# All 22 row pairs of a feed-forward as seven products on the unnormalized h, with the norm's factor multiplied into the finished rows

### What is the reference?

```python
def rmsnorm(x, g):
    y = xf * lax.rsqrt(jnp.mean(xf * xf, -1, keepdims=True) + EPS)
    return (y * g.astype(jnp.float32)).astype(x.dtype)

def conv_ffn(x, buf, W):
    u = rmsnorm(x, W['g_ffn']) @ W['w_ffn_up']          # 1024 -> 2 * 2816
    ext = jnp.concatenate([buf, u], 1)
    c = W['b_conv'] + sum(ext[:, j:j + L] * W['w_conv'][j] for j in range(CONV_W))
    a = jax.nn.silu(c[..., :D_FF]) * c[..., D_FF:]
    return a @ W['w_ffn_down'], ext[:, -(CONV_W - 1):]
```

### Which lines change?

All 22 pairs go through the seven products (PLAIN = 0). They use h as it is; only the operands T1 to T4 are prepared. The row of squares' sums that the norm's factor is made of is multiplied out behind the third product. When the quarters of a row are complete, a new step `normalized` multiplies the row in SBUF by the factor; the taps, and the rows kept for the convolution's state, wait for it. Some buffers lie elsewhere, and the third and fourth quarter of the first down weights are loaded when the last but one product of the up projection is done.

```diff
-    mean, scratch, root, acc = m.packed[:, 0:NT], m.packed[:, NT:2 * NT], at(44600, NT), at(45688, NT)
+    mean, scratch, root, acc = at(24184, NT), m.packed[:, 816:816 + NT], m.packed[:, 1504:1504 + NT], at(45688, NT)
...
-    PLAIN = 2
-    KH = KF // 2
+    PLAIN, ROW_STEPS = 0, 9
+    KH, ROWS_DONE = KF // 2, ROW_STEPS * KF
     FFN_PRODUCTS, QUARTERS, DOWN_PAIRS = 7 * (KF - PLAIN), 6, KD // 2
-    A11, A12, A21, A22 = (at(base, KH * P) for base in (12664, 12664 + KH * P, 12664 + 2 * KH * P, 3936))
-    down_s = at(17016, 4, KH * P)
+    A11, A12, A21, A22 = (at(base, KH * P) for base in (21368, 21368 + KH * P, 12664, 3936))
+    down_s = at(12664 + KH * P, 4, KH * P)
     act_t1, act_t2, act_t4 = at(40248, KH, HALF), at(43240, KH, HALF), \
         m.oa[:, :, :].rearrange("p k t -> p (k t)")[:, 0:KH * HALF].rearrange("p (k t) -> p k t", t=HALF)
     act_t3 = act_a[:, 0:KH, HALF:NT]
-    B11, B21, B22, T3, T1, T2, T4 = range(7)
+    h11, h12, h21, h22 = h[:, 0:4, 0:HALF], h[:, 0:4, HALF:NT], h[:, 4:8, 0:HALF], h[:, 4:8, HALF:NT]
+    T1, T2, T3, T4 = range(4)
     S1, S2, S3, S4 = range(4)
-    halved, summed_w = at(17016, 7, 4, HALF), at(3936, 2, 4, 4 * P)
+    halved, summed_w = at(17016, 4, 4, HALF), at(3936, 2, 4, 4 * P)
...
-        return 7 * (g // 7) + (2, 1, 2, 3, 5, 6, 7)[g % 7]
+        return ROW_STEPS * (g // 7) + (2, 1, 2, 3, 5, 6, 8)[g % 7]
...
+            if i == 0:
+                sp.wait_ge(product_full, FFN_PRODUCTS - 1)
             load_quarter(i, A21, 2, 2)
-            if i == 0:
-                sp.wait_ge(product_full, FFN_PRODUCTS - 7)
             load_quarter(i, A22, 3, 2)
...
-        for f in range(PLAIN - 1):
-            first_taps(f)
-            gated(f)
-        for f in range(PLAIN, KF):
+        take_first(0)
+        for f in range(1, KF):
             first_taps(f - 1)
             take_first(f)
             gated(f - 1)
...
-        for t in range(2 * PLAIN):
-            first = (lambda k: pe.wait_ge(h_ready, KD + k + 1)) if t == 0 else None
-            tile(T_UP + t, [(N_UP + t, 0, 8)], of_h, cut=LO, ready=first)
-            if t == 0:
-                pe.wait_ge(summed, 2 * (KD - 1))
-                pe.wait_ge(mt_act, UNITS)
-                pe.wait_ge(mt_dve, UNITS)
-                sums(acc, 4)
+
+        def row_sums():
+            pe.wait_ge(summed, 2 * (KD - 1))
+            pe.wait_ge(acc_out[1], out_count(T_UP - 1))
+            sums(acc, 2)
 
         def product(f, i, w, rhs):
             g = 7 * (f - PLAIN) + i
@@ -3027,9 +3017,13 @@
                 pe.wait_ge(quarter_out, bank_free(f, i))
             elif g >= 4:
                 p = (g - 4) // 2
-                pe.wait_ge(acc_out[p], out_count(T_UP + 2 * PLAIN - 2 + p))
+                pe.wait_ge(acc_out[p], out_count(T_UP - 2 + p))
+            if g in (6, 7):
+                pe.wait_ge(v_ready, 3)
             for k in range(4):
-                last = pe.matmul(ps[:, bank(f, i), 0:HALF], w[:, k * P:(k + 1) * P], halved[:, rhs, k, :],
+                if g in (0, 2):
+                    pe.wait_ge(h_ready, KD + 2 * g + k + 1)
+                last = pe.matmul(ps[:, bank(f, i), 0:HALF], w[:, k * P:(k + 1) * P], rhs[:, k, :],
                                  start=(k == 0), stop=(k == 3))
             last.then_inc(product_full, 1)
 
@@ -3037,17 +3031,21 @@
             a1, a2 = N_UP + 2 * f, N_UP + 2 * f + 1
             w1, w2 = ring[:, slot(a1), :], ring[:, slot(a2), :]
             sw = summed_w[:, f % 2]
-            pe.wait_ge(weights_ready, 1)
             pe.wait_ge(chunk_in[slot(a1)], landed(a1))
-            product(f, 0, w1[:, 0:4 * P], B11)
-            pe.wait_ge(weights_ready, f - PLAIN + 2)
-            product(f, 1, sw[:, S2], T2)
-            product(f, 2, w1[:, 4 * P:8 * P], B21)
-            product(f, 3, sw[:, S1], T1)
-            product(f, 4, sw[:, S3], T3)
-            product(f, 5, sw[:, S4], B22)
+            if f == 0:
+                pe.wait_ge(mt_act, UNITS)
+                pe.wait_ge(mt_dve, UNITS)
+            product(f, 0, w1[:, 0:4 * P], h11)
+            pe.wait_ge(weights_ready, f + 2)
+            product(f, 1, sw[:, S2], halved[:, T2])
+            product(f, 2, w1[:, 4 * P:8 * P], h21)
+            if f == 0:
+                row_sums()
+            product(f, 3, sw[:, S1], halved[:, T1])
+            product(f, 4, sw[:, S3], halved[:, T3])
+            product(f, 5, sw[:, S4], h22)
             pe.wait_ge(chunk_in[slot(a2)], landed(a2))
-            product(f, 6, w2[:, 4 * P:8 * P], T4)
+            product(f, 6, w2[:, 4 * P:8 * P], halved[:, T4])
...
-        dve.wait_ge(sum_full, 3)
-        dve.tensor_scalar(halves(mean[:, :]), ps[:, 4:6, 0:HALF], 1.0 / D, EPS, ALU.mult, ALU.add)\
-            .then_inc(v_ready, 1)
-        refine(2, root[:, :], mean[:, :], scratch[:, :])
-        dve.wait_ge(past_in, 32)
         r = root[:, :]
 
         def heads(row):
             return row[:, 2 + T:].rearrange("p (n s) -> p n s", s=6)[:, :, 2:6]
 
-        def plain_rows(f):
-            for p in range(2):
-                t = T_UP + 2 * f + p
-                dve.wait_ge(acc_full, full(t))
-                row = u[:, f % 2, p, :]
-                dve.tensor_tensor(row[:, 2:2 + T].rearrange("p (a b) -> p a b", a=2),
-                                  ps[:, 2 * p:2 * p + 2, 0:LO], r[:, 0:T].rearrange("p (a b) -> p a b", a=2),
-                                  ALU.mult)
-                dve.tensor_tensor(heads(row), ps[:, 2 * p + 1, LO:LO + SN].rearrange("p (n s) -> p n s", s=S),
-                                  r[:, T:NT].rearrange("p (n s) -> p n s", s=S), ALU.mult)\
-                    .then_inc(acc_out[p], 1)
-
         def halve():
-            lo, hi = slice(0, HALF), slice(HALF, NT)
-            for to, k0, n in ((B11, 0, lo), (T3, 0, hi), (B22, 4, hi), (B21, 4, lo)):
-                step.done(dve.tensor_tensor(halved[:, to], h[:, k0:k0 + 4, n],
-                                            r[:, n].unsqueeze(1).broadcast_to([P, 4, HALF]), ALU.mult))
-            step.wait()
-            step.done(dve.tensor_tensor(halved[:, T1], halved[:, T3], halved[:, B11], ALU.subtract))
-            step.wait()
-            step.done(dve.tensor_tensor(halved[:, T2], halved[:, B22], halved[:, T1], ALU.subtract))
-            step.done(dve.tensor_tensor(halved[:, T3], halved[:, B22], halved[:, T3], ALU.subtract))
-            step.wait()
-            dve.tensor_tensor(halved[:, T4], halved[:, B21], halved[:, T2], ALU.subtract).then_inc(weights_ready, 1)
+            dve.wait_ge(h_ready, 2 * KD)
+            step.wait()
+            step.done(dve.tensor_tensor(halved[:, T2], h22, halved[:, T1], ALU.subtract))
+            step.done(dve.tensor_tensor(halved[:, T3], h22, h12, ALU.subtract))
+            step.wait()
+            dve.tensor_tensor(halved[:, T4], h21, halved[:, T2], ALU.subtract).then_inc(weights_ready, 1)
+
+        def normalized(f, p):
+            row = u[:, f % 2, p, :]
+            dve.wait_ge(quarter_out, ROW_STEPS * f + (6, 8)[p])
+            dve.tensor_tensor(row[:, 2:2 + T], row[:, 2:2 + T], r[:, 0:T], ALU.mult)
+            dve.tensor_tensor(heads(row), heads(row), r[:, T:NT].rearrange("p (n s) -> p n s", s=S), ALU.mult)\
+                .then_inc(quarter_out, 1)
...
-        for f in range(PLAIN):
-            plain_rows(f)
-            if f == 0:
-                halve()
-                sum_weights(PLAIN, 0)
-                sum_weights(PLAIN, 1)
-            if f < PLAIN - 1:
-                second_taps(f)
-                third_taps(f)
-                act_tile(f)
-        for f in range(PLAIN, KF):
-            second_taps(f - 1)
-            dve.wait_ge(first_out, f - PLAIN + 1)
-            if f > PLAIN:
-                dve.wait_ge(quarter_out, 7 * (f - PLAIN))
+        for n in range(KD):
+            add_to_x(n, T_M + n)
+            dve.wait_ge(acc_out[n % 2], out_count(T_M + n))
+            weigh(n, 3)
+            if n == 4:
+                dve.wait_ge(h_ready, KD + 4)
+                step.done(dve.tensor_tensor(halved[:, T1], h12, h11, ALU.subtract))
+            if n == 6:
+                sum_weights(0, 0)
+                sum_weights(0, 1)
+        halve()
+        dve.wait_ge(sum_full, 3)
+        dve.tensor_scalar(halves(mean[:, :]), ps[:, 2:4, 0:HALF], 1.0 / D, EPS, ALU.mult, ALU.add)\
+            .then_inc(v_ready, 1)
+        refine(2, root[:, :], mean[:, :], scratch[:, :])
+        dve.wait_ge(past_in, 32)
+
+        for f in range(KF):
+            if f >= 1:
+                second_taps(f - 1)
+            dve.wait_ge(first_out, f + 1)
+            if f >= 1:
+                dve.wait_ge(quarter_out, ROW_STEPS * f)
             quarter(f, 1, None, both, first)
-            third_taps(f - 1)
-            dve.wait_ge(rows_kept, 2 * (f - 1))
+            if f >= 1:
+                third_taps(f - 1)
+            if f >= 2:
+                dve.wait_ge(rows_kept, 2 * (f - 1))
```

(28 more changed lines are left out.)

### What did one profiled run look like?

One profiled execution on the slowest core, in us unless ns is written; L12 is line 12 of the kernel. 1 busy time (PEld: TensorE's weight loads), 2 busy tenths in 40 slices (PEclk: granted clock), 3 DMA queues, 4 the chain that ended last, 5 costly groups with the idle time before them and its releaser, 6 DMA issues.

```text
span 1214.3 us, 19638 instructions
## 1 busy us (share of the span) xinstructions
PE 1199.4 (99%) x6838; PEld 952.9 (78%) x6838; DVE 690.6 (57%) x1529; ACT 326.7 (27%) x737; POOL 265.1 (22%) x441
## 2 busy tenths in 40 slices
PE   9999999999999999999999999999999999999999
PEld 8887557888888766776888886888888888888887
DVE  7866264776665250150587524288778888863331
ACT  3422623455555321121221034121211211210000
POOL 3541002444344232341521200320100101000000
PEclk9999999999999999999999999999999999999999
DMA  7432474335424699995606510222222222402240
GB/s 287 176 106 87 150 271 165 105 88 168 138 75 133 227 365 303 317 374 197 243 1 243 208 62 9 70 76 81 87 77 80 87 87 70 165 12 85 96 164 18
DMA packets 83892, 174.58 MB, mean 144 GB/s; under 512 B 11378, under 2 KB 49075, under 8 KB 82899
## 3 DMA queue, kind: packets, MB, share of 16 engines
q1 hardware_dynamic: 68338, 124.84, 30.5%
q10 hardware_dynamic: 11568, 39.06, 8.8%
q0 software_dynamic: 3888, 9.44, 2.3%
HBM read 163.21 MB, written 10.09 MB: 143 GB/s over the span
## 4 chain that ended last, share of the span: by engine, by line
PE 95%; DVE 3%; ACT 1%; issue 1%; DMA 1%; POOL 0%; ACTq 0%; SPq 0%; DVEq 0%; POOLq 0%
PE ps L3032 21%; PE ps L3069 12%; PE ps L1920 10%; PE ps L667 7%; PE ps L1372 6%; PE ps L2738 6%; PE ps L2839 4%; PE ps L2751 4%; PE ps L766 4%; PE ps L1304 2%; PE ps L1290 2%; PE ps L1276 2%; PE ps L2892 1%; PE ps L656 1%; PE ps L659 1%; PE ps L751 1%
## 5 line engine op out<-in xcount | busy, mean ns | idle before, releaser
L3032 PE MATMUL ps<-arena 128*128 128x272 f32 x1120 | 257.1, 392 | 0.6 <-DVE arena L3401 0.6
L3032 PEld LDWEIGHTS ps<-arena 128*128 128x128 f32 x1120 | 212.7, 190 | 44.9 <-DVE arena L3401 1.1
L1920 PE MATMUL ps<-arena 128*128 128x272 f32 x512 | 122.7, 395 | 0.7 <-PE ps L2029 0.7
L3069 PE MATMUL ps<-arena 128*128 128x272 f32 x528 | 121.8, 392 | 0.0
L3069 PEld LDWEIGHTS ps<-arena 128*128 128x128 f32 x528 | 100.3, 190 | 20.7
L1920 PEld LDWEIGHTS ps<-arena 128*128 128x128 f32 x512 | 95.3, 190 | 26.4 <-issue 8.3
L1372 PE MATMUL ps<-arena 128*128 128x128 f32 (+1 forms) x768 | 92.2, 276 | 0.0
L667 PE MATMUL ps<-arena 128*128 128x272 f32 x392 | 91.4, 393 | 0.0
L1372 PEld LDWEIGHTS ps<-arena 128*128 128x128 f32 x768 | 88.6, 192 | 0.1
L667 PEld LDWEIGHTS ps<-arena 128*128 128x128 f32 x392 | 74.1, 190 | 16.3 <-issue 1.3
L2686 ACT ACTIVATE arena<-arena 128x560 f32<-128x560 f32 x44 | 35.3, 847 | 159.2 <-DVE arena L3416 152.4
(11 more groups left out here) (400 smaller groups left out, 1832.3 us busy)
## 6 DMA issues: line engine op xcount, KB each, us to landing
arena<-in_w_close SPq DMA_DIRECT2D x68, 512.0 KB, 3.5
arena<-in_pages_cmp SPq DMA_DIRECT2D x128, 128.0 KB, 2.2
arena<-in_past_va ACTq DMA_DIRECT2D x6, 2048.0 KB, 12.2
arena<-in_w_down SPq DMA_DIRECT2D x16, 704.0 KB, 6.4
arena<-in_past_ka ACTq DMA_DIRECT2D x6, 1792.0 KB, 11.0
arena<-in_w_close ACTq DMA_DIRECT2D x16, 512.0 KB, 6.3
arena<-in_w_proj SPq DMA_DIRECT2D x15, 512.0 KB, 3.9
arena<-in_pages_ks SPq DMA_DIRECT2D x96, 64.0 KB, 3.3
```

Of the source, the lines that this page charges most:

```text
L1920: last_one = pe.matmul(ps[:, gate_bank(q), 0:HALF], ring[:, n % CLOSE_RING, k * P:(k + 1) * P], m.h[:, k, half * HALF:(half + 1) * HALF], ...
L3032: last = pe.matmul(ps[:, bank(f, i), 0:HALF], w[:, k * P:(k + 1) * P], halved[:, rhs, k, :], start=(k == 0), stop=(k == 3))
L3069: last = pe.matmul(ps[:, down_bank(i, j), 0:HALF], w[:, k * P:(k + 1) * P], rhs[:, k, :], start=(k == 0), stop=(k == KH - 1))
```

### How long did it take before?

| | |
|---|---|
| median of 3 runs | 1215.97 us |
| profiled execution | 1216.19 us, span 1214.3 us |
| TensorE matmul busy | 1199.4 us (99%), 6838 instructions |
| TensorE weight loads busy | 952.9 us (78%) |
| VectorE busy | 690.6 us (57%), 1529 instructions |
| ScalarE busy | 326.7 us (27%) |
| GpSimd busy | 265.1 us (22%) |
| chain that ended last | TensorE 95%, VectorE 3%, ScalarE 1%, issue 1%, DMA 1% |
| granted TensorE clock | 90% or more of full speed in all 40 slices of the page |

### What happened to the run time?

Run time stayed within half a per cent, up by 0.43%.

The changed kernel takes 1221.45 us (5 runs, 1221.15 to 1223.91), the kernel before 1215.99 us in the same runs. That is 5.46 us more. The ratio is 1.0043, 95% interval 1.0032 to 1.0054: slower by 0.43%. The time is 4.35 us above the forecast of 1217.1 and outside its range.

What follows compares the result with a forecast made beforehand. TensorE was taken to bound the whole feed-forward. The terms -3.7 - 0.65 + 3.5 + 1.6 = +0.8 us, with 0.3 added for GpSimd's adds, gave 1217.1 us, 8 times in 10 within 1215.0 to 1219.6.

Steps and rivals of the forecast that it cites:

- GpSimd's adds beside VectorE's operand sums: Start of the up projection: GpSimd's adds running beside VectorE's operand sums were to add 0.3 us.
- the fall of TensorE's clock: Start of the up projection: granted clock falls after 3.5 us of rest, giving 1219.5 us; slower by over 0.2%: chance 0.26.
- The other terms: Up projection: -3.7 us of matmuls, -0.65 us old wait, +3.5 us operand wait, +1.6 us weight-sum wait; steady pairs nothing.
- What the change removes: Two pairs of the up projection: 112 matmul instructions replace 128, -3.7 us, and a 0.65 us wait goes.
- the old wait behind the plain tiles: Before the second product pair of the old kernel: a TensorE wait of 0.65 us that should go.
- The first wait: Before the second product: TensorE waits 783.9 to 787.4, 3.5 us, while VectorE adds the last row and makes three operands.
- one of its ways to the slow side: Clock falling after 3.5 us of rest, or late pairs running over; either gives 1219.5 us; slower by over 0.2%: 0.26.
- The second wait: After the eighth product: the factor's 5.7 us chain delays the next pair's weight sums to 802.8; TensorE waits 1.6 us.
- The steady pairs and the down projection: VectorE's extra 1.6 us or so per steady pair fits its 0.92 and 0.85 us waits; nothing reaches TensorE, down projection likewise.
- The rival that had the late pairs run over by 0.2 us each: Late pairs: VectorE's 12.8 of 12.9 us runs over by 0.2 us each, 1219.5 us; slower by over 0.2%: 0.26.
- the forecast of +1.1 us: Whole kernel: +0.8 us from the four summed terms, and 0.3 us added for GpSimd's adds, giving 1217.1 us.

### Why was the prediction wrong?

**The main cause.** The kernel became 5.5 us slower (1221.45 us against 1215.99) because TensorE, after its first product on h, had to wait 5.86 us for operands that VectorE makes behind the last row of the residual, and then ran its next two products (16 matmul instructions) at 1.2 GHz, 2.07 us longer than at 2.4. A second wait of 1.69 us followed. Together that is 9.6 us in the profiled execution, against 4.5 us that the change takes away. With throw-away matmuls in the first wait and the row sums of squares multiplied out there too, the kernel took 1216.83 us against 1216.53 before (ratio 1.0003). With GpSimd's adds cut to one column as well, which leaves out most of the last row sums, it took 1214.59 us (ratio 0.9983).

**Two steps failed.** The forecast added 0.3 us for GpSimd's adds beside VectorE's operand sums, and that term measured 2.3 us. And it put the fall of TensorE's clock behind the wait at nothing in its sum, and that measured 2.07 us in the profiled execution. The other terms came out.

**What the change removes: right.** Seven products for two more pairs are 16 matmul instructions of 0.229 us fewer, 3.7 us, and the old wait behind the plain tiles (0.65 us shown, 0.81 from start to start) went too.

**The first wait: right in place, wrong in size.** The prediction said that the second product waits until VectorE has added the last row and made three operands (T2, T3 and T4), 3.5 us, and added 0.3 us in all for GpSimd's adds beside them. The wait was 5.86 us. A sum of weight blocks ahead of the last row took VectorE 1.83 us and not 0.68, and T3 took 2.42 and not 1.28, each while an add of GpSimd ran. With those adds cut to one column both were back to 0.69 and 1.28 us and TensorE's wait was 3.41 us, so the 3.5 us for a VectorE that nobody holds up were right. The step that failed is the 0.3 us: the term measured 2.3 us, 2 x 1.15, as the adds stopped VectorE for most of their own 1.33 us and did not slow it a little. The Trainium skill, "SBUF — State Buffer", section "Who interferes with whom", says that a VectorE instruction with two SBUF inputs contends with a GpSimd instruction that reads SBUF, and that the order of issue decides which of the two blocks the other. By that rule, the trace agrees: these are two-input instructions, and the T2 subtraction, which began ahead of the add (784.58 against 784.77), kept its 1.29 us while the add grew from 1.33 to 2.29 us and T3 behind it waited in turn.

**The clock: named, but at nothing in the sum.** The prediction had the fall of the granted clock after the 3.5 us of rest as one of its ways to the slow side, with a time of 1219.5 us, and left it out of the likeliest case without a reason. The granted clock fell to 0.50 near 787 and stayed there until about 793.6, so 16 instructions took 5.74 us and not 3.67. When 24 throw-away matmul instructions filled the wait, the same 16 took 3.77 us, the clock stayed at 1.00 and the kernel took 1219.71 us, ratio 1.0025 and not 1.0043. A shorter rest didn't prevent it: with GpSimd's adds cut, after 3.41 us of waiting, the same 16 took 6.78 us. The size of the term varies: with the factor's multiplication left out, behind the same wait of 5.7 us as in the changed kernel, they took 6.73 us. The Trainium skill, "TensorE: Matmul & The Clock Gate", section "What's actually happening", describes a gate that sets the array's clock by how busy it has been recently, throttled being the default. The traces agree: the clock fell in the changed kernel and in the three experiments that left TensorE a wait of 3.2 to 5.7 us, and stayed at 1.00 in the three in which the wait was filled. The kernel before had no rest of that length from which its price could be read: the longest single one in the list of TensorE's waits is 1.1 us.

**The second wait: right.** The chain from the sums to the factor, then the first quarters and the weight sums of the next pair, was to leave TensorE waiting 1.6 us; it was 1.53 us by the profile. The chain's two links had their forecast lengths too: 5.7 us from the sums' end (796.4) to the first quarter (802.14), and 4.9 us from there to the last weight sum's end (807.05). With the row sums made inside the first wait the second wait disappeared.

**The steady pairs and the down projection: right.** VectorE has 0.21 us of waiting left where it had 0.92 and 0.85, and TensorE never waits for it. With the multiplication of 512 columns left out of all 44 rows the ratio was 1.0042 against the changed kernel's 1.0043, and the stretch from the second wait's end to the down projection took 267.77 us in both. The rival that had the late pairs run over by 0.2 us each is refuted. From the start of the down projection to the end of the span it is 144.3 us, before and after.

In all, the forecast of +1.1 us against +5.5 measured missed by 2.0 us of GpSimd's share (2.3 less the 0.3) and 2.1 us of the clock; the rest, about 0.3 us, is within the runs' spread.

### What carries over to other kernels?

When an operation is moved to where it saves TensorE work, look at the moment in which its operands become ready: the plain tiles that were replaced were what TensorE did in the meantime. Price such a hole with what the other engines do beside it, and with TensorE's clock behind it: the holes of 3.4 and 5.7 us here cost twice, once as the wait and once as the slow work after it. Work whose operands are ready within the hole (here the row sums, 0.92 us) belongs there: it costs TensorE nothing extra and starts its own chain earlier.

### What did the runs show of the hardware?

- The granted clock fell from 1.00 to 0.50 in each profile in which TensorE was left to wait behind its first product on h: about 3.0 us after it had stopped in the changed kernel, 2.9 us with GpSimd's adds cut, and 5.0 us with the factor's multiplication left out. With the row sums moved into the wait it fell 4.9 us after the first product's end, just behind the sums' four instructions. In all four profiles it was then low for some 6.8 us.
- What the low clock cost depended on how much of that stretch fell on work: 2.07 us in the changed kernel (fall near 786.8, work from 789.6), 3.1 us with the adds cut (787.2 and 787.9), 3.06 us with the factor left out (789.0 and 789.8), about 3.0 us with the row sums in the wait (788.9 and 789.9). The first and the third had the same wait of 5.7 us, so the length of the wait didn't set the price.
- The same kernel didn't pay the same each time: with the adds cut, five of eight executions had a mean granted clock of 0.999 and took 1218.91 to 1219.88 us, three had 0.997 and took 1220.48 to 1220.88. The changed kernel's own five executions (four at 0.996 or 0.997, one at 0.999 with 1221.28 us) don't sort by it so clearly.
- Four matmul instructions in the middle of a wait (rests of 3.2 and 1.3 us on either side) didn't keep the clock up. Where 24 instructions filled the long wait, or 12 all but 0.66 us of the shorter one, it stayed at 1.00.
- Two adds of GpSimd cost VectorE's two-input instructions 1.15 us each, most of an add's own 1.33 us. Where VectorE's instruction had begun first, it kept its length and the add grew: from 1.33 to 2.29 us beside the subtraction that makes T2.
